# First loads of a hybrid decoder step: x and two weight units as contiguous DRAM blocks, unit 1 in quarters

**Profile.** The page is one execution under the profiler, slowest core; times in us unless marked ns, Lnnn a source line. Parts: engine busy times, 40 slices in busy tenths (PEclk is TensorE's granted clock), DMA queues, the critical chain, the costliest instruction groups (busy, mean ns, idle before and its releaser), DMA issues.

```text
span 337.5 us, 5489 instructions; the slowest of 8 cores (333.2 to 337.5 us)
## 1 busy us (share of the span) xinstructions
PE 318.4 (94%) x2193; PEld 295.8 (88%) x2193; DVE 258.7 (77%) x341; ACT 214.6 (64%) x313; POOL 46.4 (14%) x53
## 2 busy tenths in 40 slices
PE   6789999999999999999988999997999999999990
PEld 6689999999999999999988988577988888888870
DVE  2377987767779774766679998779799988888824
ACT  4366875565656654445577948767898767777720
POOL 0000000000003000100162879821000000000000
PEclk9959999999999999999999999997999999999996
DMA  7999999999559999977600898588599999996101
GB/s 186 235 335 337 326 321 272 335 345 306 182 156 332 337 345 328 314 245 251 246 6 1 318 319 283 206 275 265 195 318 320 351 341 346 312 350 247 34 0 33
DMA packets 15921, 86.48 MB, mean 256 GB/s; under 512 B 2564, under 2 KB 5068, under 8 KB 5972
## 3 DMA queue, kind: packets, MB, share of 16 engines
q1 hardware_dynamic: 15896, 86.14, 77.7%
HBM read 84.98 MB, written 1.15 MB: 255 GB/s over the span
## 4 chain that ended last, share of the span: by engine, by line
PE 75%; DVE 12%; POOL 5%; DMA 3%; issue 2%; SPq 1%; ACT 1%; POOLq 0%; DVEq 0%; ACTq 0%
PE banks L503 31%; PE banks L505 14%; PE banks L510 9%; PE banks L509 9%; PE banks L511 9%; DVE w_lo L1079 6%; POOL taps L1484 4%; DMA w_raw<-in_weights 3%; DVE x_hl L1199 1%; DVE x_res L1207 1%; SPq L428 1%; DVE row_stats L1340 1%; SPq L431 1%; POOL conv L1489 0%; DVE z_rows L1423 0%
## 5 line engine op out<-in xcount | busy, mean ns | idle before, releaser
L1079 DVE TENSOR_TENSOR w_lo<-w_raw,w_hi 128x1024 fp32r<-128x1024 f32 x154 | 182.6, 1219 | 32.5 <-ACT w_hi L830 31.4
L830 ACT ACTIVATE w_hi<-w_raw 128x1024 fp32r<-128x1024 f32 x154 | 155.9, 1051 | 34.2 <-PE banks L505 18.7
L503 PE MATMUL banks<-x_hl,w_hi 128*128 128x392 f32 x368 | 113.8, 379 | 6.3 <-DVE w_lo L1136 4.2
L505 PE MATMUL banks<-x_hl,w_lo 128*128 128x196 f32 x368 | 95.2, 259 | 0.0
L503 PEld LDWEIGHTS banks<-x_hl,w_hi 128*128 128x128 f32 x368 | 72.2, 196 | 8.4 <-DVE w_lo L1136 4.8
L505 PEld LDWEIGHTS banks<-x_hl,w_lo 128*128 128x128 f32 x368 | 73.4, 200 | 0.0
L503 PE MATMUL banks<-h_hl,w_hi 128*128 128x392 f32 x176 | 51.4, 364 | 0.0
L509 PE MATMUL banks<-w_hi,x_hi 128*68 128x256 f32 x176 | 50.2, 285 | 0.0
L510 PE MATMUL banks<-w_lo,x_hi 128*68 128x256 f32 x176 | 49.8, 283 | 0.0
L511 PE MATMUL banks<-w_hi,x_lo 128*68 128x256 f32 x176 | 49.8, 283 | 0.0
L505 PE MATMUL banks<-h_hl,w_lo 128*128 128x196 f32 x176 | 44.4, 252 | 0.0
(11 more groups left out here) (184 smaller groups left out, 332.7 us busy)
## 6 DMA issues: line engine op xcount, KB each, us to landing
w_raw<-in_weights SPq DMA_DIRECT2D x77, 1024.0 KB, 13.0
w_raw<-in_weights SPq DMA_DIRECT2D x4, 256.0 KB, 5.9
w_raw<-in_weights SPq DMA_DIRECT2D x2, 512.0 KB, 10.8
x_res<-in_x_t SPq DMA_DIRECT2D x4, 196.0 KB, 5.4
norm_rows<-in_last_norm SPq DMA_DIRECT2D x1, 544.0 KB
bias_dram<-bias_row SPq DMA_DIRECT2D x1, 512.0 KB
bias<-bias_dram SPq DMA_DIRECT2D x4, 96.0 KB
out_y<-z_rows SPq DMA_DIRECT2D x2, 136.0 KB
```

Of the source, the lines that this page charges most:

```text
L503: nc.tensor.matmul(out[:, 0:2 * w], part(w_hi, n, at), both, start=start, stop=False)
L505: return nc.tensor.matmul(out[:, 0:w], part(w_lo, n, at), hi, start=False, stop=stop)
L830: nc.scalar.activation(w_hi[:, n % SLOTS, at], raw(n)[:, at], ACT.Copy).then_inc(hi_ready, 1)
L1079: nc.vector.tensor_tensor(w_lo[:, n % SLOTS, at], raw(n)[:, at], w_hi[:, n % SLOTS, at].bitcast(F32), ALU.subtract).then_inc(lo_dve, 1)
```

**Old kernel.**

| | before |
|---|---|
| median of 3 runs | 337.72 us (337.59 to 338.94) |
| profiled execution: its time, span | 339.3 us, 337.5 us (core 6, the slowest) |
| spans of the 8 cores | 333.2 to 337.5 us |
| busy share of the span: PE, DVE, ACT, POOL | 94%, 77%, 64%, 14% |
| chain that ended last: PE, DVE, POOL, DMA | 75%, 12%, 5%, 3% |
| HBM read | 84.98 MB, 255 GB/s over the span |
| x parts: size, issue to landing | 196 KB, 5.4 us |
| quarters of unit 0 | 256 KB, 5.9 us |
| halves of unit 1 | 512 KB, 10.8 us |

**Computes.**

```python
def swiglu(x, wg, wu, wd):
    return (jax.nn.silu(x @ wg) * (x @ wu)) @ wd

def trunk_layer(x, attend, conv_prev, w_in_l, conv_w_l, w_out_l, wg_l, wu_l, wd_l, g_l, b_l):
    x = layer_norm(DN_ALPHA * x + 0.5 * swiglu(x, wg_l[0], wu_l[0], wd_l[0]), g_l[0], b_l[0])
    y, ks, vs, cs = token_mixer(x, attend, conv_prev, w_in_l, conv_w_l, w_out_l)
    x = layer_norm(DN_ALPHA * x + y, g_l[1], b_l[1])
    x = layer_norm(DN_ALPHA * x + 0.5 * swiglu(x, wg_l[1], wu_l[1], wd_l[1]), g_l[2], b_l[2])
    return x, ks, vs, cs
```

**Modification.** In DRAM, x and units 0 and 1 are laid out so that each DMA reads one contiguous block: x as four blocks of 128 x 2 x 196, each quarter of a unit as one block of 128 x 512. Before, each DMA read one stretch out of each of 128 longer rows: 1,568 bytes of x (rows of 6,272 bytes), 2 KB of unit 0, or 4 KB of unit 1 (rows of 8 KB). In SBUF nothing moves. Unit 1 is loaded, converted and waited for in four quarters instead of two halves.

```diff
-                ((0, KT), (KT, TILES)))
+                ((0, KT // 2), (KT // 2, KT), (KT, KT + KT // 2), (KT + KT // 2, TILES)))

-FIRST_QUARTERS = ((0, 0), (0, 1))
+FIRST_QUARTERS = ((0, 0), (0, 1), (1, 0), (1, 1))
...
             def load_piece(n, i):
-                at = slice(FIRST_PIECES[n][i][0] * P, FIRST_PIECES[n][i][1] * P)
-                sp.dma_start(raw(n)[:, at], weights[n][:, at]).then_inc(pieces_in[n][i], 16)
+                t0, t1 = FIRST_PIECES[n][i]
+                w = (t1 - t0) * P
+                src = bass.AP(tensor=weights.tensor, offset=(n * TILES + t0) * P * P, ap=[[w, P], [1, w]])
+                sp.dma_start(raw(n)[:, t0 * P:t1 * P], src).then_inc(pieces_in[n][i], 16)

             def load_x(i):
-                sp.dma_start(x_res[:, 2 * i:2 * i + 2, :], x_t[:, 2 * i:2 * i + 2, :]).then_inc(x_in[i], 16)
+                sp.dma_start(x_res[:, 2 * i:2 * i + 2, :], x_t[i]).then_inc(x_in[i], 16)
...
-            for i in range(2):
+            for i in range(4):
                 load_piece(1, i)
...
-            piece_hi(1, 0, hi_ready)
+            piece_hi(1, 0, first_hi)
             piece_hi(1, 1, hi_ready)
+            piece_hi(1, 2, first_hi)
+            piece_hi(1, 3, hi_ready)
...
+            dve.wait_ge(first_hi, 3)
+            piece_lo(1, 0, first_lo)
             dve.wait_ge(hi_ready, 3)
-            piece_lo(1, 0, lo_dve)
+            piece_lo(1, 1, lo_dve)
+            dve.wait_ge(first_hi, 4)
+            piece_lo(1, 2, first_lo)
             dve.wait_ge(hi_ready, 4)
-            piece_lo(1, 1, lo_dve)
+            piece_lo(1, 3, lo_dve)
...
-        out[n] = unit.reshape(P, TILES * P)
+        unit = unit.reshape(P, TILES * P)
+        if n < len(FIRST_PIECES):
+            out[n] = np.concatenate([unit[:, t0 * P:t1 * P].reshape(-1) for t0, t1 in FIRST_PIECES[n]]).reshape(P, TILES * P)
+        else:
+            out[n] = unit
...
-            "x_t": feature_major(x),
+            "x_t": np.ascontiguousarray(feature_major(x).reshape(P, KT // 2, 2, T1).transpose(1, 0, 2, 3)),
```

**Predicted.** TensorE was taken to set the end. Idle 2.6 + clock 2.6 = 5.2 us at most, capped at 3.5 by unit 2's arrival without faster landing; with partly faster landing 4.4 us was taken: 333.3 us, range 330.3 to 336.8.

**Outcome.** New time over old: 0.9922, so faster.

The changed kernel takes 0.9922 of the time of the kernel before (95% interval 0.9904 to 0.9941, 22 runs of each): 2.6 us of 337.72, to 335.1 us; its median is 335.66 us (334.94 to 340.41), that of the kernel before beside it 339.24 us.

A forecast was written before the change was run, and what follows sets the result against it.

The forecast's parts named there:

- this stretch: 9 to 12 us, unit 0's strided quarters coming in: DMA engines 92% busy at only 101 GB/s.
- this gap: TensorE's 2.63 us idle ahead of unit 1's first matmul at 17.95 us; expected to close nearly, 2.6 us at most.
- the lower clock behind it: Six microseconds after the idle time at granted clock 0.50; expected to stay up instead, 2.6 us at most.
- the prediction's open point: Early stream: if contiguous blocks run at even 200 GB/s, 256 KB takes 1.3 us instead of 2.6.
- the way it gave to the other side: Early stream: 2 KB rows themselves are slow, unit 1 in quarters takes 10 us, giving 341 us; chance of slower 0.06.
- The quarters of unit 1: Unit 1's conversion to first matmul: a quarter converts in 0.63 us instead of 1.06, saving 1.0 us.
- the faster landing: Unit 1's weights: contiguous blocks at 200 GB/s would land unit 1 2 us or more sooner.
- The limit that the prediction named: Unit 2's first low half, ready at about 21.6 us, caps the gain at 3.5 us without faster landing.
- the shift of one core: Time won in the first two units should shift everything behind them, as TensorE sets the end.
- The forecast of 4.4 us: Whole kernel: gain taken with partly faster landing, between the 3.5 us cap and 5.2 us at most.
- 0.9 us that no row sized: Unit 2's arrival: the allowance for partly faster landing, from the 3.5 us cap to the 4.4 us taken.

**Why the prediction had the mechanism and missed the size.**

**The main cause of the measured gain** is that reading the first weights from contiguous blocks keeps the early stream fast. On the same core it moved 271 GB/s in 9 to 12 us instead of 101, unit 1 was being converted at about 12.1 us instead of 15.57, and TensorE's idle time ahead of unit 1 went from 2.63 us to none. With the contiguous layout alone, and unit 1 left in halves, the kernel took 0.9871 of the time before, as the full change beside it did (0.9879). The prediction named this stretch, this gap and the lower clock behind it, and all three changed in the direction it said.

**That strided rows, not small rows, are the slow ones** was the prediction's open point; the way it gave to the other side was that 2 KB rows are slow in themselves and quarters of unit 1 would make it worse (341 us). With unit 1 in quarters but everything strided in DRAM, so with the same 2 KB rows of weights in SBUF as the full change, four cores were left at 77 to 95 GB/s in 9 to 12 us, and the kernel still was faster than before, not slower; the full change has 269 to 330 GB/s there on all eight. What differs between these two kernels is the place in DRAM; with x strided and only the weights contiguous it was 290 to 335 GB/s. The Trainium skill, page "DMA: Bandwidth & Descriptors", section "Latency and other measured facts", reports copies that lose up to half their rate when rows lie at a power-of-two pitch of 2 to 8 MiB, and advises to pad the pitch or to lay the tiles out contiguously. The runs agree with the second advice, at a pitch of 8 KB, far below those. The four cores that are that slow in 9 to 12 us change from execution to execution (0, 2, 4 and 6 in one, 1, 3, 5 and 6 in another), and the other four had their slow stretch before, in 3 to 6 us (73 to 99 and 92 to 123 GB/s). So the strided loads slowed every core, half of them at a time; why in two halves stays open.

**The quarters of unit 1 were counted by the prediction as 1.0 us of the gap, beside the faster landing.** By themselves they are worth more than that, a ratio of 0.9938 (about 2 us), since TensorE can begin unit 1 on a part of it and no core's clock falls behind the gap. But the quarters shorten the same wait that the layout removes: beside the layout they were worth nothing (0.9879 with them, 0.9871 without). The two terms overlap.

**The limit that the prediction named was not the one that held.** It said that unit 2's arrival at 21.6 us would cap the gain at 3.5 us. (It took 25.1 us for TensorE's start on unit 2 before the change; that core's timeline has 25.43, which makes the cap 3.8.) With the faster stream unit 2's conversion began at 17.48 us instead of 19.36, and on one core alone did TensorE wait for it, 0.2 us. What held was unit 0. TensorE began it at about 5.4 us instead of 6.93 on the same core, ran ahead of x, waited 2.4 us for it instead of 0.4, and worked at the lower clock until about 16 us (before, by the lengths of its matmuls, until 13.7); so unit 1 began at 16.21 us and not at 15.3, where unit 0 had ended before. On this core the early start bought nothing.

**The step that failed is the last one: the shift of one core was taken for that of the latest core, and the landing of x was put at nothing.** The forecast of 4.4 us was worked out on the slowest core of one execution, and there the shift came: that core's unit 4 started 4.6 us sooner, 1.7 us of it from the gap (2.6 at most was said) and 2.8 us from the clock, as unit 1 took 4.66 us instead of 7.48 (2.6 at most was said). That this is so near to 4.4 is in part luck, as 4.4 was the cap, which did not hold, and 0.9 us that no row sized. But the time is the latest core's. After the change another core was the latest in its start, one that had no lower clock behind its gap to win back and now waited 3.2 us for x: it started unit 4 at 31.63 us, after 31.68 before. From latest to latest the shift was 34.74 - 31.63 = 3.1 us. The first measurement gave 2.6 us (0.9922), where 4.4 was said.

In a later measurement on another chip it was 4.1 us (0.9879), and in its profiled execution no core waited longer than 2.0 us at a time for x. Over the runs behind that ratio the mean core's span went from 334.2 to 332.1 us and the slowest core's from 337.0 to 332.8: what is won on the slowest core is twice what is won on the mean one. The mean times of the changed kernel in the two measurements are 335.98 and 334.73 us. Of this difference 0.3 us comes from two of the first 21 runs, the profiled one among them, in which one core ended 2.7 and 3.3 us after the next. The rest does not come from single runs: without those two the mean time is still 335.64 us, and the fastest run of the first measurement (334.94) is as slow as the slowest behind the later ratio (334.95). Whether later x made this rest, or the chip, is not shown, as each measurement has the trace of one execution only.

**Keeping the clock up does not win that back.** With 28 warming matmuls instead of 9 the granted clock stayed at its upper level from 5.2 to 6.8 us on, through units 0 and 1 on all cores, and seven cores started unit 2 by 20.0 us. The Trainium skill, page "TensorE: Matmul & The Clock Gate", section "Part 1: The HAM clock gate", calls the throttled clock the default that activity releases, and the trace agrees: the warming matmuls went from 5 or 6 in a microsecond to 11 or 12. But unit 0 then starts at 9.2 to 10.0 us, and one core caught up with the stream, waited 2.65 us for unit 2, fell to the lower clock and set the end: 0.9941, against 0.9922 and 0.9879 for the change as it is. Over the runs behind these ratios the mean core's span is 332.2 us with the longer warm-up and 332.1 in the better of the two measurements without it, the slowest core's 334.4 and 332.8. That is where the arrival of unit 2 does bind.

**What to carry to other kernels.**

When a kernel on several cores waits for its first loads, look at the bytes moved per second beside the busy share of the DMA engines: busy engines at a third of the rate reached later mean that the layout in DRAM is worth trying before finer pieces. Two remedies for one wait need not add up; price the second with the first in place. And price a gain at the start on every core: the latest core sets the time, and after the change it may be another one, held by another load.

**What the runs showed of the hardware.**

- In 9 to 12 us, strided reads of 2 KB out of 8 KB held the DMA engines 79% to 97% busy at 77 to 124 GB/s on half of the cores, where contiguous blocks with rows of the same size in SBUF reached 269 to 338 GB/s on all. The other half had been slow in 3 to 6 us, at 73 to 123 GB/s.
- The length of an idle stretch alone did not tell whether the clock would fall behind it: in one execution of the kernel before, 1.71 us on core 0 and 2.63 us on core 6 ahead of unit 1 were followed by the lower level, 2.27 us on core 2 was not.
- At the start of an execution the listed granted clock can be wrong. Before the change core 6 is listed at 1.00 in 9 to 12 us, but its matmuls took 0.58 and 0.37 us there, as at the listed 0.50 in 18 to 21 us; from 13.7 us on they took 0.36 and 0.25.
